# A seventh K pair through the seven-product scheme in the output projection, with the residual gate kept in DRAM

**Trace summary.** The page is one execution under the profiler, slowest core; times in us unless marked ns, Lnnn a source line. Parts: engine busy times, 40 slices in busy tenths (PEclk is TensorE's granted clock), DMA queues, the critical chain, the costliest instruction groups (busy, mean ns, idle before and its releaser), DMA issues.

```text
span 2545.1 us, 31865 instructions
## 1 busy us (share of the span) xinstructions
PE 2516.9 (99%) x11335; PEld 2087.1 (82%) x11335; DVE 2020.4 (79%) x2179; ACT 1443.2 (57%) x1713; POOL 383.2 (15%) x705
## 2 busy tenths in 40 slices
PE   6999999999999999999999999999999999999999
PEld 5888888888888888888888888888888888888887
DVE  6999999999888666775777777668787878888885
ACT  6887667655555466655666666543444443555553
POOL 0000000000000000224656665201111111100000
PEclk9999999999999999999999999999999999999999
DMA  9999999999999666556777777689999999876675
GB/s 352 362 330 347 352 363 352 380 368 349 373 343 299 180 195 187 163 160 194 211 210 212 208 212 211 205 299 364 347 366 314 363 317 362 271 233 200 199 231 165
DMA packets 393714, 709.32 MB, mean 279 GB/s; under 512 B 38242, under 2 KB 101972, under 8 KB 393044
## 3 DMA queue, kind: packets, MB, share of 16 engines
q1 hardware_dynamic: 370656, 695.05, 81.8%
q0 software_dynamic: 22384, 12.10, 2.1%
q10 hardware_dynamic: 516, 0.13, 0.0%
HBM read 694.55 MB, written 7.88 MB: 276 GB/s over the span
## 4 chain that ended last, share of the span: by engine, by line
PE 97%; SPq 1%; DVE 1%; ACT 0%; issue 0%; DMA 0%; DVEq 0%; ACTq 0%
PE ps_acc L1674 27%; PE ps_acc L1610 25%; PE ps_acc L1612 25%; PE ps_t L1610 3%; PE ps_t L1612 3%; PE ps_t L1674 3%; PE ps_acc L1628 2%; PE ps_acc L1626 2%; SPq L643 1%; PE ps_acc L1667 0%; PE ps_acc L1668 0%; PE ps_acc L1666 0%; PE ps_t L1749 0%; PE ps_t L1666 0%; PE ps_t L1668 0%; PE ps_t L1667 0%
## 5 line engine op out<-in xcount | busy, mean ns | idle before, releaser
L758 ACT ACTIVATE w_hi<-land 128x1024 fp32r<-128x1024 f32 x860 | 910.1, 1060 | 930.9 <-PE ps_acc L1612 574.2
L1034 DVE TENSOR_TENSOR w_lo<-land,w_hi 128x1024 fp32r<-128x1024 f32 x860 | 1048.9, 1222 | 387.9 <-ACT w_hi L758 381.6
L1610 PE MATMUL ps_acc<-w_hi,h_hi 128*128 128x512 f32 x2324 | 906.7, 390 | 0.6 <-ACT w_hi L758 0.6
L1612 PE MATMUL ps_acc<-w_hi,h_lo 128*128 128x512 f32 x2324 | 904.5, 389 | 0.0
L1674 PE MATMUL ps_acc<-w_lo,h_hi 128*128 128x512 f32 x2564 | 685.7, 389 | 0.4 <-DVE w_lo L1034 0.4
L1674 PEld LDWEIGHTS ps_acc<-w_lo,h_hi 128*128 128x128 f32 x2564 | 481.0, 188 | 101.3 <-DVE w_lo L1034 1.5
L1610 PEld LDWEIGHTS ps_acc<-w_hi,h_hi 128*128 128x128 f32 x2324 | 436.3, 188 | 92.0 <-issue 1.0
L1612 PEld LDWEIGHTS ps_acc<-w_hi,h_lo 128*128 128x128 f32 x2324 | 436.3, 188 | 89.7
L1043 DVE SCALAR_TENSOR_TENSOR acc<-ada_ring,cvec,acc 128x1024 f32<-128x1024 f32 (+1 forms) x291 | 300.2, 1032 | 14.7 <-DMA ada_ring<-in_w_ada 7.6
L615 POOL DMA_DIRECT2D store<-xz x512 | 273.3, 543 | 197.2 <-DVE xz L1395 158.3
L1451 DVE SCALAR_TENSOR_TENSOR racc<-res_land,cvec,racc 128x1024 f32<-128x1024 f32 x124 | 158.2, 1276 | 0.6 <-DMA res_land<-in_w_ada 0.6
(11 more groups left out here) (303 smaller groups left out, 2427.8 us busy)
## 6 DMA issues: line engine op xcount, KB each, us to landing
land<-in_w_in SPq DMA_DIRECT2D x384, 512.0 KB, 5.5
land<-in_w_gate SPq DMA_DIRECT2D x256, 512.0 KB, 4.8
ada_ring<-in_w_ada SPq DMA_DIRECT2D x160, 512.0 KB, 6.1
res_land<-in_w_ada SPq DMA_DIRECT2D x128, 512.0 KB, 7.8
land<-in_w_out SPq DMA_DIRECT2D x92, 512.0 KB, 4.7
ada_ring<-in_w_ada SPq DMA_DIRECT2D x140, 256.0 KB, 4.9
land<-in_w_br_attn SPq DMA_DIRECT2D x64, 512.0 KB, 4.6
land<-in_w_br_rnn SPq DMA_DIRECT2D x64, 512.0 KB, 7.4
```

Of the source, the lines that this page charges most:

```text
L758: act.activation(w_hi[:, n % PARTS], land[:, n % LAND], ACT.Copy).then_inc(hi_rdy, 1)
L1034: dve.tensor_tensor(w_lo[:, n % PARTS], land[:, n % LAND], w_hi[:, n % PARTS].bitcast(F32), ALU.subtract).then_inc(split_done, 1)
L1610: pe.matmul(sums[:, t], l_hi(kk, t), w_hi[:, n % PARTS, kk], start=first and kk == 0 and not added, stop=False, skip_group_check=added)
L1612: ins = pe.matmul(sums[:, t], l_lo(kk, t), w_hi[:, n % PARTS, kk], start=False, stop=False, skip_group_check=added)
```

**Old kernel.**

- median of 3 runs (2546.21 to 2546.6): 2546.28 us
- the profiled execution's own time: 2546.97 us
- its span in the trace: 2545.1 us
- share of the span that PE, DVE, ACT and POOL are busy: 99%, 79%, 57%, 15%
- mean share of the DMA engines from 2000 to 2200 us (units below 768), and from 2200 us on: 0.95, 0.62 to 0.70

**Task.**

```python
D_MODEL, SEQ = 4096, 256
mod = jnp.dot(silu(c), w_ada) + b_ada
shift, scale, gate_res = jnp.split(mod, 3, axis=-1)
...
merged = (g_a * y_a.astype(f32) + g_r * y_r.astype(f32)).astype(dt)
out = jnp.einsum('bsd,de->bse', merged, w_out)
x = (x.astype(f32) + gate_res[:, None, :] * out.astype(f32)).astype(dt)
```

**Patch.**

- `PATTERN` has 7 S and 9 O: a pair is 18 plain units and 7 S (before 20 and 6), and 854 units in all. S1 comes two O after S0, where four O stood between them. The seventh K pair is number 1, the second half of merged chunk 0.
- `COMB_AT` begins two units earlier, with five combinations before the first pair (before four) and two in it, at J+2 and J+4.
- The combinations of seven K pairs need more SBUF. `res_gate` shrinks from eight chunks to two. When two chunks of the gate are summed, SP stores their row (4 KB) to `rg_dram`; later SP reads it back, broadcast to 128 partitions, chunk by pair, for `gate_chunk`, `gate_whole` and the last chunk.
- SP gets new waits: for the store before the bias of the next two chunks is loaded, and for the last use of `res_gate` before it is read again. The bias load stands two units later.

```diff
-PATTERN = "SOOOOSOSOSOSOSOO"
-SEVEN = [2 * i for i in range(PATTERN.count("S"))]
+PATTERN = "SOOSOSOSOSOSOSOO"
+SEVEN = [0, 2, 4, 6, 8, 10, 1]
...
-COMB_AT = {N_O + 6 + 2 * i if i < 4 else N_O + GU + 2 + 4 * (i - 4): i for i in range(SEVENS)}
+COMB_AT = {N_O + 4 + 2 * i if i < 5 else N_O + GU + 2 + 2 * (i - 5): i for i in range(SEVENS)}
...
-        res_gate = at("res_gate", [P, CH, CW], F32, blk(0))
+        res_gate = at("res_gate", [P, 2, CW], F32, blk(0))
+        pair_tiles = lambda i: chunk_t[SEVEN[i] // 2][:, :, SEVEN[i] % 2 * UK:SEVEN[i] % 2 * UK + UK]
...
-        comb_hi = at("comb_hi", [P, SEVENS, UK, NT, P], F32R, blk(16))
-        comb_lo = at("comb_lo", [P, SEVENS, UK, NT, P], F32R, blk(16) + SEVENS * 2 * K)
+        comb_hi = at("comb_hi", [P, SEVENS, UK, NT, P], F32R, blk(4))
+        comb_lo = at("comb_lo", [P, SEVENS, UK, NT, P], F32R, blk(4) + SEVENS * 2 * K)
...
-                if N_R <= n < N_O and (n - N_R) % (2 * (GU + RU)) == 8:
+                if N_R <= n < N_O and (n - N_R) % (2 * (GU + RU)) == 10:
                     q = (n - N_R) // (2 * (GU + RU))
-                    sp_.dma_start(res_gate[:, 2 * q:2 * q + 2].rearrange("p a n -> p (a n)"),
+                    if q:
+                        sp_.wait_ge(rg_kept, q * 16)
+                    sp_.dma_start(res_gate[:].rearrange("p a n -> p (a n)"),
                                   b_ada_v[:, 2 * D + q * 2 * CW:2 * D + (q + 1) * 2 * CW]
                                   .to_broadcast([P, 2 * CW])).then_inc(rbias_in, 16)
+                if n - 7 in RSUM_AT:
+                    q = RSUM_AT.index(n - 7)
+                    sp_.wait_ge(rg_rdy, 2 * q + 2)
+                    sp_.dma_start(rg_dram[:, 2 * q * CW:2 * (q + 1) * CW],
+                                  res_gate[0:1].rearrange("p a n -> p (a n)")).then_inc(rg_kept, 16)
+                if n == N_O + 10:
+                    sp_.wait_ge(rg_kept, CH // 2 * 16)
+                    sp_.dma_start(res_gate[:, 0], rg_dram[:, 0:CW].to_broadcast([P, CW])).then_inc(rg_in, 16)
+                for q in range(JOINT):
+                    if n == JOINT_AT[q] + 9:
+                        sp_.wait_ge(out_rdy, q + 1)
+                        sp_.dma_start(res_gate[:].rearrange("p a n -> p (a n)"),
+                                      rg_dram[:, (2 * q + 1) * CW:(2 * q + 3) * CW].to_broadcast([P, 2 * CW])
+                                      ).then_inc(rg_in, 16)
...
-                dve.wait_ge(rg_rdy, CH)
+                dve.wait_ge(rg_in, 16)
...
-                dve.tensor_tensor(sums, sums, res_gate[:, 2 * q + 1:2 * q + 3].unsqueeze(2)
+                dve.wait_ge(rg_in, 16 * (q + 2))
+                dve.tensor_tensor(sums, sums, res_gate[:].unsqueeze(2)
```

More of the change, by code:

```diff
@@ L582, in build @@
         f_dram = nc.dram_tensor("f_dram", (HEADS, SEQ), F32).ap()
+        rg_dram = nc.dram_tensor("rg_dram", (1, D), F32).ap()
+        rg_kept, rg_in = sem("rg_kept"), sem("rg_in")
         block = ctx.enter_context(nc.Block())
@@ L731, in _ @@
                                   ).then_inc(res_in[i % RES_SLOTS], 16)
-                if N_R <= n < N_O and (n - N_R) % (2 * (GU + RU)) == 8:
+                if N_R <= n < N_O and (n - N_R) % (2 * (GU + RU)) == 10:
                     q = (n - N_R) // (2 * (GU + RU))
-                    sp_.dma_start(res_gate[:, 2 * q:2 * q + 2].rearrange("p a n -> p (a n)"),
+                    if q:
+                        sp_.wait_ge(rg_kept, q * 16)
+                    sp_.dma_start(res_gate[:].rearrange("p a n -> p (a n)"),
                                   b_ada_v[:, 2 * D + q * 2 * CW:2 * D + (q + 1) * 2 * CW]
                                   .to_broadcast([P, 2 * CW])).then_inc(rbias_in, 16)
+                if n - 7 in RSUM_AT:
[12 more added lines that the diff above has]
+                                      ).then_inc(rg_in, 16)
+                if n == N_END + 9:
+                    sp_.wait_ge(out_rdy, JOINT + 1)
+                    sp_.dma_start(res_gate[:, 0], rg_dram[:, (CH - 1) * CW:].to_broadcast([P, CW])).then_inc(rg_in, 16)
                 if n in X_AT:
@@ L903, in comb_round @@
                 act.wait_ge(comb_rdy, i + 1)
-                act.activation(by_block(comb_hi[:, i]), by_tile(chunk_t[i][:, :, 0:UK]), ACT.Copy).then_inc(comb_h, 1)
+                act.activation(by_block(comb_hi[:, i]), by_tile(pair_tiles(i)), ACT.Copy).then_inc(comb_h, 1)
             def seven_round(s):
@@ L1251, in comb_sums @@
             def comb_sums(i):
-                dve.wait_ge(mt_rdy, i + 1)
-                (a11, a21), (a12, a22) = [[chunk_t[i][:, :, kk, t] for t in range(NT)] for kk in range(UK)]
+                dve.wait_ge(mt_rdy, SEVEN[i] // 2 + 1)
+                (a11, a21), (a12, a22) = [[pair_tiles(i)[:, :, kk, t] for t in range(NT)] for kk in range(UK)]
                 st.did(dve.tensor_tensor(a22, a21, a22, ALU.subtract))
@@ L1262, in comb_low @@
                 dve.wait_ge(comb_h, i + 1)
-                dve.tensor_tensor(by_block(comb_lo[:, i]), by_tile(chunk_t[i][:, :, 0:UK]),
+                dve.tensor_tensor(by_block(comb_lo[:, i]), by_tile(pair_tiles(i)),
                                   by_block(comb_hi[:, i].bitcast(F32)), ALU.subtract).then_inc(comb_l, 1)
@@ L1546, in _ @@
                     for i, bank in enumerate((ps_c, ps_d)):
-                        dve.tensor_tensor(res_gate[:, 2 * q + i], bank[:], res_gate[:, 2 * q + i], ALU.add
+                        dve.tensor_tensor(res_gate[:, i], bank[:], res_gate[:, i], ALU.add
                                           ).then_inc(rg_rdy, 1)
@@ L1552, in _ @@
             dve.wait_ge(x_last_in, 16)
+            dve.wait_ge(rg_in, 16 * (JOINT + 2))
             dve.wait_ge(added, 16 * (CH - 1))
@@ L1555, in _ @@
                 dve.wait_ge(unit_done, N_ALL - 1 + t + 1)
-                st.did(dve.tensor_tensor(whole[:, t], accs[ACC_OF[-1]][:, t], res_gate[:, CH - 1], ALU.mult))
+                st.did(dve.tensor_tensor(whole[:, t], accs[ACC_OF[-1]][:, t], res_gate[:, 0], ALU.mult))
                 st.sync()
```

**Forecast.** PE was taken to bound the pairs, with DVE next. Heads 5.40 + 1.42, combinations 0.16, matmuls -2.04 gave 4.94 us longer, so the median 2546.28 becomes 2551.2, range 2548 to 2555.5.

**Effect.** New time over old: 1.0020, so close to no change.

The changed kernel takes 2552.37 us (median of 17 runs, 2550.59 to 2553.49) beside 2547.07 for the kernel before in the same comparison (17 runs, 2546.21 to 2548.39): ratio 1.0020, 95% interval 1.0013 to 1.0027, 5.30 us longer. Forecast were 4.94 us longer and 2551.2, with 2548.0 to 2555.5 as range. The result lies on the 0.2% line (5.1 us) and its interval does not say on which side.

What follows compares the result with a forecast made beforehand.

Steps and rivals of the forecast that it cites:

- Heads of the second and third pair: At J+3, S1 and S2, PE waits for late DVE low parts: 2.70 us lost a pair, 5.40 for two.
- Head of the first pair: At J+3, S1 and S2, PE loses 2.01 us to late DVE steps, less today's 0.59: 1.42 more.
- The earlier combinations: First combination stands before `w_lo` of unit 773, making the last transpose and PE's wait for that chunk 0.16 us longer.
- up to 1.2: Before the first pair, the 256 KB gate read might delay the last chunk by 1.2 us; counted only in the forecast's width.
- The nine matmuls: In each pair one O of 24 matmuls becomes an S of 21: 2.04 us off PE in all.
- Sum: Whole kernel: 5.40 + 1.42 + 0.16 - 2.04 = 4.94 us longer, median 2551.2.
- The lower end, 1.6: Low side of the width: without the 0.11 at 14 waits, and with S2 in time, 1.6 us longer, 2547.9.
- S2's 1.94: Waits at S2 in the pairs, 1.94 us in all, taken off if S2 were in time.
- No wait of ACT for `land`: Sign listed for the forecast: ACT would have no wait for `land` or `four`.
- Hidden: Rival: DVE's new work in the pairs stays hidden and only the matmuls go, 2543.7 us; chance 0.08.
- SP held: Rival: SP waits for the gate stores' landing at four places, up to 11 us more, 2562; chance 0.07.
- The clock falls: Rival: short waits at pair heads drop PE to 1.2 GHz, 10.2 us a pair, 30.6 in all, 2582; chance 0.03.

Runs made afterwards that it cites:

- The order alone: Kernel before with its six S in the new places, S1 two O behind S0, combinations and gate as before: ratio 1.0026, 2553.75 us.
- the best version: Changed kernel, join/gate (first two pairs) and gate_chunk at J+1, later read, last chunk rounded later, combinations at units 772-778, J+1, J+4, J+8: 2545.05 us, ratio 0.9992.
- the gate alone: Changed kernel with the pattern, K pairs and combinations of before, so only the residual gate in DRAM is new: ratio 1.0004, 2547.83 us.

**Why the prediction was right, and where not.**

- **Heads of the second and third pair, 2.70 each.** Right, wait by wait. Lateness and restart of the second pair, forecast and measured: `w_lo` 0.65 and 0.64, `raw_lo` 0.76 and 0.74, `odd_lo` 0.46 and 0.45; S2 `raw_lo` 0.37 and 0.31, `odd_lo` 0.46 and 0.45; together 2.59, and 2.53 in the third. The growth from S0 to S0, forecast 2.70 - 0.68 = 2.02, is 2.03 and (to the end) 2.01; that it fits so closely is partly luck, since the five waits came out 0.11 and 0.17 short and as much again is spread over PE's other steps. The order alone gives the same waits, and the join moved takes them away, so the cause is shown, not only its size.
- **Head of the first pair.** Forecast 2.01 (0.51, 0.76, 0.46, 0.28), measured 1.90 (0.50, 0.80, 0.39, 0.21). From S0 to S0 it is +0.52 where 1.42 - 0.68 = 0.74 was due: 0.1 is this, and the rest S0 itself, whose `odd_lo` was 0.2 less late than before.
- **The earlier combinations, 0.16.** The combination's own part was right (the transpose is 0.14 later), but the wait grew by 0.93. What failed is the step that gave the read of 256 KB ahead of the first pair no price and left its "up to 1.2" to the width of the range; it costs about 0.4 in the mean of eleven profiles. The other 0.4 is scatter between two profiles, whose cause is open.
- **The nine matmuls, -2.04.** Right: 11335 - 11326, and the best version gets them back.
- **Sum.** In the traces +4.56 from S0 on; with 0.14 for the combination and 0.4 for the read that makes 5.1. The profiled executions differ by 5.02, the medians by 5.30. Forecast 4.94: the heads came out a little smaller, and the read, left out, made up for it by chance.
- **The range and the signs.** The lower end, 1.6, does not follow from its terms: 3.4 less S2's 1.94 is 1.5, or 2.0 if the 0.11 of S2's five waits is not taken off twice. "No wait of ACT for `land`" was no sign of anything: ACT waits for loads 5.6 us from 2200 on, in four places, but 6.9 us in three places before, and PE waits at none of them.
- **Rivals.** "Hidden" fell: DVE could not begin `w_lo` sooner, its idle 4.15 us ahead of 2340.41 are still there. "SP held" fell: PE is busy 799.92 of 800 us in the stretch of the stores, and the gate alone leaves the pairs as they were. The trace gives the store no landing time, but SP issues it at 1816.88 and, behind the wait for its landing, the bias load at 1824.50, so it landed within 7.6 us; at the next two stores the bias load comes 8.2 behind, the three units that the order gives it. "The clock falls" did not happen: 1.00 (the 2.4 GHz level) in each stretch from 1400 to 2500, through 14 short waits. The Trainium skill, "TensorE: Matmul & The Clock Gate", A second HAM failure mode: psum-queue depth-cycling, tells of short pauses that make the clock go back and forth; waits of up to 0.9 us, four or five in 15 us, did not do it here.

**What to carry to other kernels.**

When an engine near its limit gets its work in another order, lay the new order over the old trace step by step, with the distances from start to start, the 0.06 of the signal and the 0.11 of the restart: here that came within 0.2 us a head, while its busy share (84%) said that all would fit. Look for the idle stretch just before the crowded one, and move what is not urgent into it (the join at J+1), but follow each moved step to the end of its chain: a step that stands behind it in an engine's order, or loads that come late or beside another DMA. A saving of 2 us in matmuls is kept only if every such place is paid for.

**What was not expected of the hardware.**

- One read of 256 KB through SP's queue made POOL's 32 KB DMAs for the last chunk land later: in 4.0 to 4.2 us (the median of the 16) in the five kernels that have it beside them, in 3.5 to 3.7 in the six that have not. The DMA share in that stretch (2220 to 2226 us) is 0.89 in the changed kernel, after 0.82 before. The Trainium skill, "DMA: Bandwidth & Descriptors", Anatomy of one DMA, gives 2.0 us and the bytes over 436 GB/s for one DMA from GpSimd, 2.1 us for 32 KB as an estimate by that page; here, between SBUF tiles and beside other loads, the 3.6 of before and the 4.1 of the changed kernel decide.
- Weight loads issued beside the third pair's accumulating DMA to y land in 7.7 us in place of 4.5 in the changed kernel, where the last read of the gate is issued among them, and in 7.0 in place of 3.7 in the kernel before, which has no such read. PE does not see it in either; with join and gate earlier it loses 1.26 us to such loads.
